# Gates scattered by adding DMAs without merging on VectorE, with zeroing, row order and a scratch layout moved

## The chip, the cores and the metric

The kernel runs on one core of a Trainium2 chip. The metric is the device time of one execution in microseconds; lower is better. Three executions of the kernel before took 3839.47, 3841.73 and 3856.85 us; their median, 3841.73 us, is what the prediction refers to.

## The reference

One inference step of a streaming encoder layer on 512 prompt tokens and 64 sample tokens (576 in all, model width 2048). Everything is float32.

```python
proj = x @ w_in                                  # q | k | v | u
att  = band attention of q, k, v                 # 16 heads x 64, chunks of 64, 8 chunks back, learned bias
ssm  = s5(u)                                     # 64 groups x 16 channels, 64 complex states, then gelu and a gate
mix  = concat(rmsnorm(att), rmsnorm(ssm)) @ w_out
x1   = layer_norm(alpha * x + mix)
x2   = layer_norm(alpha * x1 + peer(x1))

def peer(x):                                     # 8 heads, 128 x 128 experts of one neuron each
    s = scores of two half queries against 128 keys each
    v1, i1 = top_k(s[0], 16); v2, i2 = top_k(s[1], 16)
    top_s, pos = top_k(v1 + v2 (all 256 pairs), 16)
    idx = i1 * 128 + i2 at pos;  g = softmax(top_s)          # 8 x 16 = 128 experts a token
    hid = gelu(x . u_tab[idx]) * g
    return sum over the 128 of hid * v_tab[idx]
```

An expert that two heads of one token choose counts twice: its gates add up.

## The kernel before

**Tokens.** The 576 tokens are five tiles of `TILES`: tile 0 the first 128 prompt tokens, tile 1 the 64 sample tokens, tiles 2 to 4 the other 384 prompt tokens. Tiles 0 and 1 ("A", 192 columns) go through projection, state space, attention, output product and first layer norm ahead of tiles 2 to 4 ("B", 384 columns). All weights come as slabs of 1 MB through a ring of two (`weights`, `slab`, L1595 on TensorE): slabs `N_UA`, `N_VA`, `N_KA`, `N_QA`, then `N_MA` (output product of A) and `N_WA` (queries of the experts), then the same for B, ending with `N_MB` and `N_WB`.

**Experts, by rows.** Tiles 0, 1 and 2 fetch the rows of their experts. `ROWS` is the list of 640 such rows: 192 of `peer_u` and 192 of `peer_v` for tiles 0 and 1, then 128 and 128 for tile 2. GpSimd issues one indirect gather of 1 MB for each (`gather`, L660) into one of five or six slots, and VectorE does one operation on 128 x 2048 elements for each (`one_row`, L1405 for dot products, L1417 for weighted sums). A slot comes free when VectorE has used it. The rows have no place of their own in the program: `rows(n)` on VectorE does the next n of the list, and such calls stand between all of VectorE's other work from tile 0's choice of experts to the end.

**Experts, densely.** Tiles 3 and 4 (256 tokens) multiply with all 16384 experts, in 128 blocks. First half: `ut` blocks of 1 MB times the tokens (TensorE L1936), gelu on ScalarE, stored to `ascr`. Second half: for each block the activations and the gates are read back (`block_in`), VectorE multiplies them (`gated_block`, L1382), and TensorE multiplies with a `peer_v` block of 1 MB and sums over all blocks (L1942). SyncE issues all of these transfers (`experts_in`, `block_in`).

**Gates.** The gates of tiles 3 and 4 must lie in DRAM as a table of 16384 experts by 256 tokens, `gate_scr` (16.8 MB), with zeros wherever a token did not choose an expert. SyncE zeroes the table in the first part of the program from the tile `zG`, with 16 writes of 1 MB (`NZERO // ZPART`), one in each of the first 16 rounds of the state space's loop over `GP` pairs of groups. VectorE chooses the experts of one token tile head by head (`head`, `decode`), turns the logits into gates (`gate`), and then, since an expert can be chosen by several heads, merges: `merge` (L1374) takes for each of the 128 chosen slots the sum of all gates of the token that name the same expert, one operation a slot, so 256 for the two tiles. Every slot of the same expert then holds the same sum, and the order in which they are written doesn't matter. GpSimd writes them with 256 indirect puts (`put_gates`, L672), each with one element for each of the 128 tokens. After each head's 16 puts it waits until all earlier ones of the tile have landed. Puts stand in GpSimd's program behind gathers: from gather `R_PUT[0]` = 348 on, `PUTS` = 3 puts follow each gather. SyncE fetches no gate block before all 256 have landed, and VectorE does all rows up to `R_S` = 450 before the first `gated_block`; the other 190 rows are spread evenly over the second half.

**Before B's attention.** ScalarE copies the state space's outputs out of PSUM and stores them to `yscrB` in 32 pieces; SyncE loads them back as `yB` in one transfer; VectorE adds the skip term (L1489), ScalarE takes the gelu, TensorE and ScalarE make the gates of the state space, VectorE multiplies (L1500), and after a root mean square over TensorE and ScalarE VectorE normalizes (L1505, L1507). Then come 48 units of attention (8 pairs of heads, 3 token tiles, 2 heads). On VectorE a unit is `front` (add the bias and take the minimum of the negative scores, L1216), one row, and `back` (reciprocal L1224 and the diagonal matrix of reciprocals, L1225). TensorE needs that diagonal to turn the unit's probabilities (`turn`, L1721).

The order of the work on VectorE in this part and the order of GpSimd's gathers and puts are written out by hand:

```python
            for v in range(NUB):
                u = NUA + v
                if v + 1 < NUB:
                    front(u + 1)
                rows()
                back(u)
...
                for _ in range(PUTS):
                    if at_put < NT_D * KK and i >= R_PUT[at_put // KK]:
                        put_gates(at_put)
                        at_put += 1
```

## Time and profile before

| | |
|---|---|
| three executions | 3839.47, 3841.73, 3856.85 us |
| the profiled execution | 3853.2 us, its span 3851.4 us |
| busy, TensorE | 3341.0 us (87%) |
| busy, VectorE | 2307.3 us (60%) |
| busy, GpSimd | 1236.1 us (32%) |
| busy, ScalarE | 320.9 us (8%) |
| read and written in HBM | 326 GB/s over the span |

PE is TensorE's matmuls and PEld its weight loads, DVE is VectorE, ACT ScalarE, POOL GpSimd, SP SyncE; an engine's name with a q behind it is its sequencer, where DMAs are issued. L660 is line 660 of the kernel. Most tiles are views of one array, so the trace names them all `arena`; `low` and `acc` are the two halves of PSUM. The granted clock is the share of TensorE's full speed, 1.0 for 2.4 GHz and 0.5 for 1.2 GHz. The DMA share is the mean busy share of the 16 DMA engines. The share of busy time is an average over stretches with different limits, so the rows are read stretch by stretch.

### The profile page before, as it was taken

The numbers are of one execution on the slowest core, as the hardware profiler recorded it, in microseconds if no ns is written. First come the engines' busy times: TensorE is split into PE (matmuls) and PEld (weight loads), VectorE is DVE, ScalarE is ACT, GpSimd is POOL, SyncE is SP. The second block draws the span as 40 slices with busy tenths as digits, with TensorE's granted clock in tenths as the row PEclk, the third lists the DMA queues.
The fourth block names the chain that finished last, engine by engine and source line by source line (L and its number), as shares of the span: only waits on it lengthen the run. The fifth ranks groups of instructions, "written<-read, shape, count | busy, mean of one in ns | idle before, by whom it ended". The sixth has DMA issues, their size and how long they took to land.

```text
span 3851.4 us, 34751 instructions
## 1 busy us (share of the span) xinstructions
PE 3341.0 (87%) x13256; PEld 2289.3 (59%) x13256; DVE 2307.3 (60%) x3582; ACT 320.9 (8%) x810; POOL 1236.1 (32%) x1017
## 2 busy tenths in 40 slices
PE   7789699978866879869999999999607999999998
PEld 6588589535634545545788888888503444444443
DVE  4230220979987666787799997433354557555555
ACT  1111311000002320000100000000000000000000
POOL 2320000122232212232221135677772334444441
PEclk8799899999986669989999999999858999999999
DMA  8975355898996769989998888998679999999995
GB/s 263 329 222 143 128 188 190 278 398 329 344 413 242 256 241 422 416 345 421 389 405 302 318 281 314 347 323 312 222 286 390 413 414 402 414 412 415 413 414 219
DMA packets 323782, 1248.83 MB, mean 324 GB/s; under 512 B 72032, under 2 KB 170880, under 8 KB 188576
## 3 DMA queue, kind: packets, MB, share of 16 engines
q0 software_dynamic: 101760, 676.77, 44.8%
q1 hardware_dynamic: 189120, 556.40, 39.4%
q10 hardware_dynamic: 32736, 13.44, 1.4%
q8 instruction: 106, 1.74, 0.2%
q14 instruction: 60, 0.49, 0.0%
HBM read 1181.80 MB, written 74.10 MB: 326 GB/s over the span
## 4 chain that ended last, share of the span: by engine, by line
PE 36%; DVE 26%; DMA 22%; POOL 9%; issue 4%; SPq 1%; ACT 1%; ACTq 0%; DVEq 0%; POOLq 0%
PE low L1595 13%; DMA arena<-gate_scratch 9%; PE acc L1942 7%; PE low L1942 7%; POOL gate_scratch L672 6%; DVE arena L1405 6%; DVE acc L1417 5%; DMA arena<-in_peer_u,arena 4%; POOL arena L660 3%; DVE arena L1374 2%; DMA arena<-in_peer_v,arena 2%; DMA arena<-in_w 2%; PE low L1721 2%; DMA gate_scratch<-arena 2%; DVE arena L1284 1%
## 5 line engine op out<-in xcount | busy, mean ns | idle before, releaser
L1595 PE MATMUL low<-arena 128*128 128x192 f32 (+1 forms) x4096 | 1068.0, 420 | 99.1 <-DMA arena<-in_w 75.5
L1595 PEld LDWEIGHTS low<-arena 128*128 128x128 f32 x4096 | 740.4, 196 | 375.8 <-DMA arena<-in_w 73.2
L1936 PE MATMUL low<-arena 128*128 128x256 f32 x4096 | 886.0, 380 | 7.4 <-DMA arena<-in_ut 7.4
L1936 PEld LDWEIGHTS low<-arena 128*128 128x128 f32 x4096 | 779.4, 190 | 113.8 <-issue 7.5
L660 POOL DMA_INDIRECT arena<-in_peer_u,arena x320 | 398.8, 1246 | 1171.9 <-DVE arena L1405 829.5
L660 POOL DMA_INDIRECT arena<-in_peer_v,arena x320 | 453.9, 1418 | 942.7 <-DVE acc L1417 549.4
L1942 PE MATMUL acc<-arena 128*128 128x512 f32 x1024 | 473.8, 607 | 188.9 <-DVE arena L1382 188.9
L1417 DVE SCALAR_TENSOR_TENSOR acc<-arena,acc 128x2048 f32<-128x2048 f32 x190 | 447.3, 2354 | 168.9 <-DMA arena<-in_peer_v,arena 139.1
L1405 DVE SCALAR_TENSOR_TENSOR arena<-arena,acc 128x2048 f32<-128x2048 f32 x192 | 436.1, 2285 | 72.4 <-DMA arena<-in_peer_u,arena 68.1
L1942 PEld LDWEIGHTS acc<-arena 128*128 128x128 f32 x1024 | 197.3, 195 | 448.1 <-issue 447.8
L1942 PE MATMUL low<-arena 128*128 128x512 f32 x1024 | 459.8, 592 | 0.0
L1405 DVE SCALAR_TENSOR_TENSOR arena<-arena 128x2048 f32<-128x2048 f32 x128 | 291.4, 2289 | 251.2 <-DMA arena<-in_peer_u,arena 251.2
L672 POOL DMA_INDIRECT gate_scratch<-arena x256 | 299.3, 1169 | 134.7 <-issue 73.7
L1942 PEld LDWEIGHTS low<-arena 128*128 128x128 f32 x1024 | 194.6, 190 | 245.0 <-issue 245.0
L1417 DVE SCALAR_TENSOR_TENSOR arena<-arena 128x2048 f32<-128x2048 f32 x128 | 300.4, 2347 | 5.4 <-DVE arena L1367 0.4
L1382 DVE TENSOR_TENSOR arena<-arena 128x256 f32<-128x256 f32 x128 | 53.9, 424 | 400.6 <-DMA arena<-gate_scratch 400.3
L913 ACT ACTIVATE arena<-low 128x256 f32<-128x256 f32 x128 | 49.2, 384 | 834.0 <-PE low L1936 834.0
L1721 PEld LDWEIGHTS low<-arena 128*128 128x128 f32 x320 | 60.5, 273 | 94.9 <-DVE arena L1225 86.3
L1721 PE MATMUL low<-arena 128*128 128x128 f32 x320 | 76.3, 391 | 45.1 <-DVE arena L1225 38.6
L1280 DVE MAX8 arena<-arena 128x8 f32<-128x128 f32 (+1 forms) x120 | 40.4, 337 | 97.4 <-ACT arena L893 93.9
L1374 DVE SCALAR_TENSOR_TENSOR arena<-arena 128x128 f32<-128x128 f32 x256 | 90.1, 352 | 10.2
L1129 DVE TENSOR_TENSOR arena<-arena 128x256 f32<-128x256 f32 x32 | 15.8, 495 | 119.4 <-PE acc L1642 118.9
(279 smaller groups left out, 1899.0 us busy)
## 6 DMA issues: line engine op xcount, KB each, us to landing
arena<-in_w SPq DMA_DIRECT2D x128, 1024.0 KB, 6.8
arena<-in_ut SPq DMA_DIRECT2D x128, 1024.0 KB, 7.7
arena<-in_peer_v SPq DMA_DIRECT2D x128, 1024.0 KB, 14.6
gate_scratch<-arena SPq DMA_DIRECT2D x16, 1024.0 KB, 9.7
expert_scratch<-arena SPq DMA_DIRECT2D x64, 256.0 KB, 8.7
arena<-expert_scratch SPq DMA_DIRECT2D x128, 128.0 KB, 13.3
arena<-gate_scratch SPq DMA_DIRECT2D x128, 128.0 KB, 16.3
arena<-toeplitz_scratch SPq DMA_DIRECT2D x64, 128.0 KB, 4.6
```

The lines of the kernel that those rows point to most:

```text
L660: pool.indirect_dma_start(out=slot[j], out_offset=None, in_=a["peer_" + kind], in_offset=bass.IndirectOffsetOnAxis(ap=idx[:, t * KK + s:t ...
L672: pool.indirect_dma_start(out=gate_scr, out_offset=bass.IndirectOffsetOnAxis(ap=idxe[:, e:e + 1], axis=0), in_=rowg[NGU + t][:, e % KK:e % ...
L913: nc.scalar.activation(astg[j // 2 % 2][:, j % 2, :], L[j % 4][:, 0:NSD], ACT.Gelu).then_inc(a_out, 1)
L1280: link(nc.vector.max(v[:, 0:8], x))
L1374: link(stt(same, eid[t], eid[t][:, s:s + 1], w_, ALU.is_equal, ALU.mult, accum_out=rowg[t][:, s:s + 1]))
L1382: tt(Wd[j % 4], Wd[j % 4], Gd[j % 4], ALU.mult).then_inc(w_ready, 1)
L1405: stt(slot[j], slot[j], 1.0, x1f[2] if t == 2 else acc[:, :], ALU.mult, ALU.mult, accum_out=dots[:, t * KK + s:t * KK + s + 1]).then_inc(u ...
L1417: stt(held, slot[j], wv_, held, ALU.mult, ALU.add).then_inc(used, 1)
L1595: ins = mm(L[n % 2][:, 0:width], wring[n % 2][:, k, :], rhs(k), start=k == 0, stop=k == KT - 1)
L1721: ins = mm(L[2][:, P * k:P * k + P], S[:, P * k:P * k + P], dg, start=True, stop=True)
L1936: ins = mm(L[j % 4][:, 0:NSD], ud[j % 4][:, k, :], lane(catB, k)[:, P:NB], start=k == 0, stop=k == KT - 1)
L1942: return mm(Yd[t][:, 512 * c:512 * c + 512], Wd[j % 4][:, P * t:P * t + P], vd[j % 4][:, 512 * c:512 * c + 512], start=j == 0, stop=j == E ...
```

## The change

- The merges are gone. A put is now an indirect DMA that adds to what lies in the table (`compute_op=ALU.add`), and its source are the gates themselves (`wts`). The puts of a tile may begin as soon as its `gate` is done (`weighed`). The wait for earlier puts at each head stays.
- The zeroing goes from the first rounds of the state space's loop to the weights of `N_MA` and `N_WA`: 32 writes of 0.5 MB, one behind each of the 32 slabs, from another tile `zG` that VectorE sets after A's attention. VectorE's wait for all zeros moves from the building of `GW` to unit 8 of B's attention.
- Puts: from gather 322, two behind each gather, in place of 348 and three. `R_S` is 470 in place of 450, so 170 rows are left to the second half.
- Rows: fewer of them stand ahead of B's attention (101 done at its start, before 116) and of the layer norms (52 and 50 in place of 55 and 53), more in the choice of experts for tiles 3, 4 and 2 (4, 4 and 3 ahead of each head, in place of 3, 2 and 2).
- `yscrB` has the layout of its reader, one run of 12288 bytes a partition instead of eight of 1536. The same bytes are stored in 64 pieces instead of 32.
- Ahead of B's attention VectorE decodes tile 1 before it waits for `yB`, does the products with the state space's gates without rows between them, and normalizes inside the attention, in unit 3.
- In a unit of B's attention the row comes after `back`.

```diff
-ZPART = 4
+ZPART = 2
...
-R_PUT = [348, 374]
-PUTS = 3
-R_S = 450
+R_PUT = [322, 358]
+PUTS = 2
+R_S = 470
...
-        yscrB = nc.dram_tensor("y_scratch_b", [1024, SL, CB], F32).ap()
+        yscrB = nc.dram_tensor("y_scratch_b", [8, SG, 8, SL, CB], F32).ap()
...
-                if g == 0:
-                    sp.wait_ge(zero_gates, 1)
-                if g < NZERO // ZPART:
-                    sp.dma_start(gate_scr.rearrange("(p k n) o -> p k (n o)", p=P, n=ZCOL)[:, ZPART * g:ZPART * g + ZPART],
-                                 zG.unsqueeze(1).to_broadcast([P, ZPART, ZCOL])).then_inc(gates_zeroed, 16)
...
-            weights(N_MA + 2, 16)
+            sp.wait_ge(zero_gates, 1)
+
+            def zero_part(g):
+                sp.dma_start(gate_scr.rearrange("(p k n) o -> p k (n o)", p=P, n=ZCOL)[:, ZPART * g:ZPART * g + ZPART],
+                             zG.unsqueeze(1).to_broadcast([P, ZPART, ZCOL])).then_inc(gates_zeroed, 16)
+
+            for g in range(16):
+                weights(N_MA + 2 + g, 1)
+                zero_part(g)
             sp.wait_ge(xin_free, 1)
             tokens(1, xinA)
-            weights(N_WA, 16)
+            for g in range(16):
+                weights(N_WA + g, 1)
+                zero_part(16 + g)
...
-            sp.dma_start(yB, yscrB.rearrange("(m p) s c -> p m (s c)", p=P)).then_inc(y_moved[1], 16)
+            sp.dma_start(yB, yscrB.rearrange("g h m s c -> (g h) (m s c)")).then_inc(y_moved[1], 16)
...
                 if e % KK == 0:
-                    pool.wait_ge(merged, t + 1)
+                    pool.wait_ge(weighed, t + 1)
                     pool.wait_ge(gates_zeroed, 16 * (NZERO // ZPART))
                 elif e % TOPK == 0:
                     pool.wait_ge(put[t], 16 * (e % KK))
                 pool.indirect_dma_start(
                     out=gate_scr, out_offset=bass.IndirectOffsetOnAxis(ap=idxe[:, e:e + 1], axis=0),
-                    in_=rowg[NGU + t][:, e % KK:e % KK + 1], in_offset=None).then_inc(put[t], 16)
+                    in_=wts[:, NGU * KK + e:NGU * KK + e + 1], in_offset=None, compute_op=ALU.add).then_inc(put[t], 16)
...
-            rows(20)
+            rows(6)
+            dve.wait_ge(y_done[1], GP)
+            decode(1, rows)
+            rows(8)
             dve.wait_ge(y_moved[1], 16)
...
                 if v + 1 < NUB:
                     front(u + 1)
+                back(u)
                 rows()
-                back(u)
+                if v == 3:
+                    ssm_normed()
                 if v == 8:
+                    dve.wait_ge(gates_zeroed, 16 * (NZERO // ZPART))
                     gate(0)
...
             for h in range(PH):
-                rows(2)
+                rows(4)
                 head(4, h)
                 if h == 2:
                     gate(3)
-                if h >= 3:
-                    merge(3, KK * (h - 3) // 5, KK * (h - 2) // 5)
+                    dve.sem_inc(weighed, 1)
             decode(4, rows)
```

How instructions stand on an engine before and after is shown at three places. The first is VectorE ahead of B's attention. Before, with L1405 the rows, L1489 the skip term, L1299 the start of the decode and L1500 the products with the state space's gates:

```order
L1405 SCALAR_TENSOR_TENSOR arena<-arena,acc 128x2048 x20
L1489 SCALAR_TENSOR_TENSOR arena<-arena 128x384 x4
L1405 SCALAR_TENSOR_TENSOR arena<-arena,acc 128x2048
L1489 SCALAR_TENSOR_TENSOR arena<-arena 128x384 x4
L1405 SCALAR_TENSOR_TENSOR arena<-arena,acc 128x2048
L1299 TENSOR_SCALAR arena<-arena 128x128
```

After the change, where L1400 are the rows, L1333 the last operation of the decode, L1487 the skip term and L1493 the products:

```order
L1400 SCALAR_TENSOR_TENSOR arena<-arena,acc 128x2048 x6
L1304 TENSOR_SCALAR arena<-arena 128x128
...
L1333 TENSOR_TENSOR arena<-arena 128x128
...
L1400 SCALAR_TENSOR_TENSOR arena<-arena,acc 128x2048 x8
L1487 SCALAR_TENSOR_TENSOR arena<-arena 128x384 x8
L1400 SCALAR_TENSOR_TENSOR arena<-arena,acc 128x2048 x2
L1493 TENSOR_TENSOR arena<-arena 128x384 x8
L1206 MEMSET arena 64x2x64
```

The decode now stands ahead of the skip term, and behind it only two rows are left before the attention's first operation (the MEMSET of L1206).

The second is VectorE in two units of B's attention. Before, L1216 is `front` (two instructions), L1405 the row, L1224 and L1225 are `back`:

```order
L1216 ISA arena<-low,arena 128x384
L1216 ISA arena 128x1
L1405 SCALAR_TENSOR_TENSOR arena<-arena,acc 128x2048
L1224 RECIPROCAL arena<-arena 128x1
L1225 TENSOR_SCALAR arena<-arena 128x128
```

After the change, L1219 is `front`, L1227 and L1228 are `back`, L1400 is the row:

```order
L1219 ISA arena<-low,arena 128x384
L1219 ISA arena 128x1
L1227 RECIPROCAL arena<-arena 128x1
L1228 TENSOR_SCALAR arena<-arena 128x128
L1400 SCALAR_TENSOR_TENSOR arena<-arena,acc 128x2048
```

The row has gone from ahead of the diagonal to behind it.

The third is GpSimd where the puts begin. Before, L660 are gathers and L672 puts:

```order
L660 DMA arena<-in_peer_v,arena 128x2048 x23
L672 DMA gate_scratch<-arena 4194304x1 x3
```

After the change, L664 are gathers and L676 puts:

```order
L664 DMA arena<-in_peer_v,arena 128x2048 x131
L676 DMA gate_scratch<-arena 4194304x1 x2
L664 DMA arena<-in_peer_v,arena 128x2048
L676 DMA gate_scratch<-arena 4194304x1 x2
L664 DMA arena<-in_peer_v,arena 128x2048
```

The puts begin 26 gathers earlier and stand two, not three, behind each gather, so they spread over 128 gathers in place of 86.

## Rows read from the trace of the kernel before

**Rows 1.** Windows: start:end, length, PE PEld DVE ACT POOL busy us, PEclk, DMA share, GB/s.

```profile
70.00:165.00 95.00, 61.01 (x453) 48.85 (x451) 25.42 (x51) 16.25 (x57) 29.69 (x41) 0.75 1.03 355
505.00:590.00 85.00, 83.11 (x460) 72.71 (x461) 19.78 (x18) 9.96 (x34) 0.00 (x0) 1.00 0.54 187
...
1185.00:1424.00 239.00, 198.00 (x687) 126.47 (x688) 159.00 (x306) 65.01 (x162) 47.37 (x50) 0.62 0.69 239
1869.00:2755.00 886.00, 885.77 (x4096) 779.08 (x4096) 599.42 (x1351) 57.59 (x137) 403.66 (x350) 1.00 0.89 328
2404.00:2804.00 400.00, 350.77 (x1626) 308.44 (x1624) 137.44 (x106) 19.59 (x51) 288.56 (x236) 0.94 0.84 297
2755.00:2898.00 143.00, 0.00 (x0) 0.00 (x0) 69.21 (x61) 0.45 (x2) 102.16 (x71) 0.52 0.69 258
2898.00:3760.00 862.00, 822.43 (x1882) 359.76 (x1883) 483.65 (x386) 2.13 (x4) 348.81 (x183) 0.98 1.02 409
```

**Rows 2.** Chain of waits, 60 to 300 us (start, us, what).

```profile
97.96 18.09 DMA c_scratch<-arena
...
149.47 11.15 DMA c_scratch<-arena
```

**Rows 3.** DMA issues of the page (engine, count, KB each, median us to landing).

```profile
gate_scratch<-arena SPq DMA_DIRECT2D x16, 1024.0 KB, 9.7
```

**Rows 4.** DMA issues, 500 to 690 us.

```profile
arena<-in_w SPq DMA_DIRECT2D x29, 1024.0 KB, 4.8
```

**Rows 5.** Chain of waits, 1000 to 1260 us.

```profile
1049.78 5.67 ACTq L975
...
1080.05 34.33 DMA arena<-y_scratch_b
```

**Rows 6.** Timeline of VectorE, 1000 to 1240 us (start, us, instruction, count, idle before).

```profile
1054.54 2.29 DVE L1405 SCALAR_TENSOR_TENSOR arena<-arena,acc 128x2048 f32<-128x2048 f32 x1
...
1118.73 2.20 DVE L1489 SCALAR_TENSOR_TENSOR arena<-arena 128x384 f32<-128x384 f32 x4
...
1123.06 0.22 DVE L1299 TENSOR_SCALAR arena<-arena 128x128 uint32<-128x128 uint32 x1
...
1151.10 0.29 DVE L1319 SCALAR_TENSOR_TENSOR arena<-arena 128x128 uint32<-128x128 f32 x1
```

**Rows 7.** Timeline of TensorE, 1020 to 1240 us.

```profile
1119.41 23.54 PE L1595 MATMUL low<-arena 128*128 128x384 f32 x64 [19.61 <-DMA arena<-in_w]
```

**Rows 8.** Timeline of VectorE, 1404 to 1426 us: attention units.

```profile
1410.05 2.28 DVE L1405 SCALAR_TENSOR_TENSOR arena<-arena,acc 128x2048 f32<-128x2048 f32 x1
...
1414.59 0.69 DVE L1216 CUSTOM_DVE_ANT_0 arena<-low,arena 128x512 f32<-128x512 f32 x1 [1.85 <-PE low L1721]
```

**Rows 9.** Timeline of VectorE, 1800 to 1900 us: choice of experts begins.

```profile
1862.08 7.27 DVE L1417 SCALAR_TENSOR_TENSOR acc<-arena,acc 128x2048 f32<-128x2048 f32 x3 [14.62 <-ACT arena L893]
1869.27 0.29 DVE L1280 MAX8 arena<-arena 128x8 f32<-128x128 f32 x1
...
1876.31 7.27 DVE L1417 SCALAR_TENSOR_TENSOR acc<-arena,acc 128x2048 f32<-128x2048 f32 x3 [0.21 <-DVE arena L1284]
```

**Rows 10.** GpSimd's groups, 2404 to 2804 us (busy, mean ns | idle before).

```profile
L672 POOL DMA_INDIRECT gate_scratch<-arena x176 | 215.1, 1222 | 99.9 <-issue 50.6 <-DMA gate_scratch<-arena 49.3
L660 POOL DMA_INDIRECT arena<-in_peer_u,arena x45 | 59.5, 1322 | 13.7 <-issue 13.7
L660 POOL DMA_INDIRECT arena<-in_peer_v,arena x14 | 13.7, 977 | 4.3 <-issue 3.7 <-DVE acc L1417 0.6
```

**Rows 11.** The puts' line (ns min/median/max, first and last start).

```profile
L672 POOL DMA_INDIRECT gate_scratch<-arena x256: 968/973/3038, 2214.0 to 2838.2; - x128
```

**Rows 12.** Timeline of GpSimd, 2600 to 2660 us.

```profile
2598.61 2.63 POOL L672 DMA_INDIRECT gate_scratch<-arena  x1 [0.30 <-issue]
```

**Rows 13.** Timeline of TensorE, first and last products of the second half.

```profile
2898.29 6.05 PE L1942 MATMUL acc<-arena 128*128 128x512 f32 x8 [143.51 <-DVE arena L1382]
...
3826.18 13.90 PE L1942 MATMUL low<-arena 128*128 128x512 f32 x32
```

More of the change, by code:

```diff
@@ L274, in build @@
         idxe = at(FO + 1920, NT_D * KK).bitcast(U32)
-        same = at(FO + 3556, KK)
         sh2 = at(FO + 2176, 256)
@@ L1040, in _ @@
                 scores(t)
-            products(0, 24)
+            products(0, 27)
             gates(3)
-            products(24, 48)
+            products(27, 50)
             gates(4)
-            products(48, 72)
+            products(50, 72)
             gates(2)
@@ L1059, in _ @@
             nc.vector.memset(eps_rms, RMS_EPS)
-            nc.vector.memset(zG, 0.0).then_inc(zero_gates, 1)
             link(nc.vector.memset(ones, 1.0))
@@ L1247, in _ @@
             ins.then_inc(cat_ready, 1)
+            dve.wait_ge(o_done, NUA)
+            nc.vector.memset(zG, 0.0).then_inc(zero_gates, 1)
             dve.wait_ge(rt_done, 2)
@@ L1368, in weighted @@
                 dve.sem_inc(wts_ready, 1)
-            def merge(t, lo, hi_):
-                w_ = wts[:, t * KK:(t + 1) * KK]
-                for s in range(lo, hi_):
-                    link(stt(same, eid[t], eid[t][:, s:s + 1], w_, ALU.is_equal, ALU.mult,
-                             accum_out=rowg[t][:, s:s + 1]))
-                if hi_ == KK:
-                    dve.sem_inc(merged, 1)
-                link.zero()
             def gated_block(j):
@@ L1489, in _ @@
                 ins = stt(ym, uPB[:, m].rearrange("p s c -> p (s c)"), dvec[:, m:m + 1], ym, ALU.mult, ALU.add)
[L1490 to L1496 removed]
+            ins.then_inc(yd_ready, 1)
+            rows(2)
             for m in range(8):
@@ L1500, in _, with ssm_normed @@
                 tt(ym, ym, gtB[m % 2], ALU.mult).then_inc(gated, 1)
-                if m % 2:
-                    rows()
-            rows(2)
-            dve.wait_ge(rt_done, 3)
-            link(nc.vector.reciprocal(rsB, rsB))
-            for m in range(8):
-                ins = stt(tokB[:, m, :].rearrange("p (c s) -> p s c", s=SL), sc_(yB[:, NB * m:NB * m + NB]),
-                          gS[:, m:m + 1], sc_(rsB), ALU.mult, ALU.mult)
-            link(ins)
-            dve.sem_inc(rs_used, 1)
-            dve.sem_inc(cat_ready, 1)
-            link.zero()
+            def ssm_normed():
+                dve.wait_ge(rt_done, 3)
+                link(nc.vector.reciprocal(rsB, rsB))
+                for m in range(8):
+                    ins = stt(tokB[:, m, :].rearrange("p (c s) -> p s c", s=SL), sc_(yB[:, NB * m:NB * m + NB]),
+                              gS[:, m:m + 1], sc_(rsB), ALU.mult, ALU.mult)
+                link(ins)
+                dve.sem_inc(rs_used, 1)
+                dve.sem_inc(cat_ready, 1)
+                link.zero()
             front(NUA)
@@ L1531, in _ @@
             link.zero()
-            rows(55)
+            rows(52)
             for t in range(NGA, NT):
@@ L1535, in _ @@
                 rows(2)
-            rows(53)
+            rows(50)
             dve.wait_ge(keys_in, 48)
@@ L1539, in _ @@
             for h in range(PH):
-                rows(3)
+                rows(4)
                 head(3, h)
@@ L1543, in _ @@
             for h in range(PH):
-                rows(2)
+                rows(4)
                 head(4, h)
```

24 lines of the change are left out of this document (8 added, 16 removed).

## Prediction

> **What bounds the kernel now.** I read the table of windows first [rows 1]. The span falls into stretches with different limits. From 1869 to 2755 us TensorE is busy for 885.8 of 886 us: the dense expert products bound that stretch. From 2755 to 2898 it does nothing for 143 us. From 2898 on it runs the second half (gated products times `peer_v`) with DMA at 409 GB/s and a share of 1.02: TensorE and DMA are both nearly full. The reader should see that a saving on VectorE is worth nothing by itself; it counts only where it makes one of the idle stretches shorter.
>
> What the 143 us wait for stands in GpSimd's queue. The 256 puts (indirect writes of the gates into `gate_scr`) start at 2214.0 and the last is issued at 2838.2 [rows 11]; SyncE fetches no gate block before all have landed, and VectorE first does all rows up to `R_S`. The first product of the second half is at 2898.29 [rows 13], 60 us after the last put. In 2404 to 2804 GpSimd issues 176 puts and 59 gathers [rows 10]: with the idle time before each, a put takes (215.1 + 99.9) / 176 = 1.79 us and a gather (59.5 + 13.7 + 13.7 + 4.3) / 59 = 1.55. A row with three puts is thus 6.9 us of GpSimd's time, and VectorE is busy only 137 of those 400 us [rows 1]: GpSimd is the bound there, and what decides is when it may begin. It begins late because VectorE must first choose the experts and merge the gates of tile 3.
>
> **The change, part by part.** All times are of the profiled execution (3853.2 us, 11.5 above the median of the three runs).
>
> 1. *Zeros out of the first 165 us.* 16 writes of 1 MB leave SyncE's queue [rows 3]. There the DMA share is 1.03 while TensorE is busy 61 of 95 us [rows 1], and the chain twice waits for a 128 KB store, 18.09 and 11.15 us [rows 2]. At most the 16.8 MB go at 409 GB/s: -41. At least nothing, if the 5 MB of the bias table fill the gap. Two stores at about 5 us each instead would give -19: I take -20.
>
> 2. *Zeros in again*, 32 writes of 0.5 MB, each behind a weight slab of `N_MA` and `N_WA` in the same queue. TensorE hides them now: 83 of 85 us busy with DMA at 0.54 [rows 1], and a slab lands in 4.8 us [rows 4]. If that cover fails it costs the same 41 us; I take +5. The wait for `zero_gates` is for one small memset on VectorE, and SyncE has already waited for the later `cat_ready`; the wait moved to unit 8 of the attention finds it long done. Both nothing.
>
> 3. *From the last head of tile 1 to the attention.* VectorE starts 20 rows at 1054.54, ends adding the skip to `yB` at 1120.9 and starts the decode at 1123.06 [rows 6]. The load of `yB` takes 34.33 us [rows 5], and the next slab waits 19.61 us behind it in the queue [rows 7]. Now the decode (28 us, to 1151 [rows 6]) and 14 rows stand ahead of the skip: 1054.5 + 14 + 28 + 21 = 1118, plus 4 us, so the skip is done no earlier than before; but the load is off the path if it shrinks to anything under 30 us, and after the skip the 64 us to the first score at 1185 lose the decode (28), eight rows (18) and the normalization (8, which now stands inside the attention). VectorE's own work would leave 10 us; the chain gelu, gates, sigmoids, squares through ScalarE and TensorE I put at 28. That is -36. ScalarE issues eight more stores per block; one of them stood 5.67 us [rows 5], and the slabs behind wait for it, but they are no longer last. Term: -35, between -10 and -45.
>
> 4. *Row behind the diagonal.* The 48 units take 239 us, 5.0 each, and VectorE is busy for 159 of them, 3.3 each [rows 1]. It does `front`, row, `back`, and then waits for TensorE to turn the scores, up to 1.85 us; the row holds the diagonal up for its 2.28 us [rows 8]. With the diagonal first, TensorE works while VectorE does the row; the unit costs the larger of VectorE's own 3.3 and TensorE's work. TensorE is busy 198 of the 239 us, 4.1 a unit at a granted clock of 0.62 [rows 1]. So between 3.4 (VectorE's own) and 5.0 (as now); I take TensorE's 4.1, 4.2 with what happens where the head pair changes: 202 us, and the normalization's 8 inside. 239 - 210 gives -29; I take -25, between -60 and +10. The Trainium skill (TensorE: Matmul & The Clock Gate, Part 1) has the clock throttled until sustained activity releases it; by that, a busier TensorE would go to 2.4 GHz here and the term would be near -60.
>
> 5. *Fewer rows in front of the two layer norms* (55 to 52, 53 to 50): TensorE's slabs end at the same time as the rows, or later, so nothing.
>
> Together -75: the dense products begin at about 1794 and cannot end before 2680.
>
> 6. *No merges, later rows, earlier puts.* VectorE is at the choice of experts at 1862.08; three rows take 7.27 us and one head 7.0 [rows 9]. Afterwards, from 1787: eight heads with four rows (7.0 + 9.7 each) 134, the decode 29, three more heads 50, a gate and two rows 6. That makes 219, so the first put comes at 2006, instead of 2214 (352 after the start). The 256 merge instructions are the larger part of that difference.
>
> 7. *Two puts a row.* The rows that carry them become 128: 128 x 1.55 + 256 x 1.79 = 657 us if a put that adds costs what a put that writes costs. That is not in the trace. It can't cost less, since the same 128 elements go out. For the upper end I take a held put, 2.63 us where a free one is 0.97 [rows 11, 12]: 1.41 us over today's mean of 1.22 [rows 10]. It is nearest to the plain put, but must read its target too. By the mean, about one put in seven is held today; if nearly twice as many are, that is +0.2 us each, +51. Last put: 2006 + 657 + 51 = 2714. Behind it stand 20 rows to `R_S` = 470 instead of 17 to 450: 60 + 3 x 3.5 = 71. First product of the second half: 2785, well behind 2680, so TensorE is still not the bound. That is 113 earlier than 2898.
>
> 8. *Second half.* It lasts from 2898.3 to 3840.1 [rows 13], 942 us; 862 of it hold 822 us of TensorE [rows 1]. Twenty gathers of 1 MB fewer are 51 us of DMA at 409 GB/s, but only some 60 us of waiting is there to be removed, and the transfers still come in bursts. I take -34, between 0 and -51.
>
> Sum: -113 - 34 = -147, which is 3706 against 3853.2, or **3694 against the median of 3841.7**.
>
> **The rivals.**
> - *The adding put is free* (no +0.2). Nothing in GpSimd's rows says that a queue entry is longer for it. Then 3643. Chance 0.26.
> - *The adding put costs half as much again to issue*, because each element now needs three entries (read, read, write) for two: 0.49 us on 0.97, 125 us instead of 51. That gives 3768. Chance 0.14. The Trainium skill (Collectives: The Full Stack, section The bandwidth ceiling) says that an add in the DMA engine reads two sources and so takes two read descriptors per piece instead of one. No row here shows such a put yet.
> - *The adding put blocks the queue* (the slower side). Puts and gathers are issued into one queue, GpSimd's. If reading each target holds what stands behind it, every put is a held one: 1.4 us more each, 358 us in place of 51, first product at 3092, end 4001. It decides from 0.78 us a put on, where the whole gain of 147 is eaten. For it: the held puts are there now, and after every 16 puts GpSimd waits for them to land, 49.3 us in this stretch [rows 10]; against it: the median put takes 0.97 [rows 11]. Chance 0.11; where it just eats the gain, no change, 0.03.
> - *The head start is smaller*: TensorE's clock stays low in the attention (term 4 at +10) and the zeros aren't hidden (term 2 at +41). That is 71 more: 3765. Chance 0.06.
>
> **How the numbers follow.** The forecast has 0.40. About 0.5% (19 us) is what a measurement of this kernel can tell from no change. The forecast, the free put, the half-dearer one and the smaller head start are all faster: 0.86. No change 0.03, slower 0.11. The range 3600 to 3800 takes in those four cases with their unknown costs and leaves out the blocked queue and the tails.
>
> **What would show it.** Right: first put near 2006, last near 2714, first product of the second half near 2785, dense products from 1794; the `yB` load under 20 us; 4.2 us an attention unit; TensorE's gap between the halves at some 105 us. The mean of a put with the idle time before it against 1.79 us settles the largest term. Wrong: a gather that waits for landed puts, VectorE waiting for rows in the choice of experts before the first put, weight slabs that land later than 5.3 us beside the zeros, or a second half as long as before.

## The result and the profile after

| | kernel before | changed kernel |
|---|---|---|
| median, us | 3849.29 (4 runs, 3839.47 to 3857.92) | 3808.99 (4 runs, 3803.24 to 3810.45) |
| ratio | | 0.9893 (95%: 0.9870 to 0.9915) |
| profiled execution, us | 3853.2 | 3808.97 |
| dense products begin | 1868.7 | 1813.8 |
| first put, last put | 2214.0, 2838.2 | 2029.9, 2815.9 |
| first product of the second half | 2898.3 | 2893.0 |
| second half, us | 942 | 902 |

The kernel is faster by 1.1%, 40 us; forecast were 147. The dense products begin 55 us earlier and the first put 184 us earlier, but the last put only 22 and the second half only 5. TensorE's gap between the halves has become longer, 184 us instead of 143.

The windows of the changed kernel (columns as in [rows 1]), the last four lines being the stretch of the weight slabs of `N_MA` and `N_WA`, B's attention from its first score to its last turn, the gap, and the second half:

```profile
70.00:165.00 95.00, 74.66 (x596) 62.66 (x594) 30.70 (x64) 20.50 (x73) 42.16 (x58) 0.86 0.78 239
505.00:590.00 85.00, 75.46 (x388) 63.76 (x387) 19.78 (x18) 8.66 (x28) 0.00 (x0) 0.96 0.75 225
...
1164.50:1347.40 182.90, 149.54 (x678) 97.77 (x677) 160.27 (x311) 66.10 (x163) 44.96 (x48) 0.82 0.81 300
2709.00:2893.00 184.00, 0.07 (x1) 0.00 (x0) 87.57 (x78) 0.64 (x2) 126.88 (x77) 0.51 0.75 263
2893.00:3795.50 902.50, 886.50 (x2048) 391.39 (x2048) 483.31 (x387) 2.72 (x6) 300.80 (x166) 0.99 0.97 384
```

Against [rows 1]: in the early stretch TensorE is busy for 75 us instead of 61 and DMA has room; from 505 to 590 it is the other way round, TensorE has fallen from 83.11 to 75.46 us though DMA's share is only 0.75; and the attention runs at a granted clock of 0.82 where it was 0.62 (a mean over the two levels, 1.2 and 2.4 GHz).

The puts, by the line view of `gate_scratch` (ns min/median/max, first and last start) and by GpSimd's groups from 2030 to 2816 us (busy, mean ns | idle before):

```profile
L676 POOL DMA_INDIRECT gate_scratch<-arena x256: 1547/1577/3619, 2029.9 to 2815.9; - x128
```

```profile
L676 POOL DMA_INDIRECT gate_scratch<-arena x256 | 456.7, 1784 | 134.0 <-issue 73.8 <-DMA gate_scratch<-arena 60.3
L664 POOL DMA_INDIRECT arena<-in_peer_u,arena x66 | 92.6, 1403 | 20.1 <-issue 20.1
L664 POOL DMA_INDIRECT arena<-in_peer_v,arena x61 | 62.4, 1024 | 20.5 <-issue 16.8 <-DVE acc L1412 3.3 <-DVE acc L1409 0.5
```

The shortest put takes 1547 ns; before, the median was 973 [rows 11]. So it isn't that more puts are held: every put is dearer by 0.6 us. The wait for landed puts, 60.3 us, is what it was over the whole of before's puts (60.9), and the gathers between the puts cost what they did. With its idle time a put takes (456.7 + 134.0) / 256 = 2.31 us where I had taken 1.99.

The DMA issues from 440 to 710 us (count, KB each, median us to landing), and of the page the groups of the weight slabs and of the second half's products (busy, mean ns | idle before, releaser):

```profile
arena<-in_w SPq DMA_DIRECT2D x34, 1024.0 KB, 8.6
gate_scratch<-arena SPq DMA_DIRECT2D x30, 512.0 KB, 9.5
```

```profile
L1589 PE MATMUL low<-arena 128*128 128x192 f32 (+1 forms) x4096 | 1075.4, 422 | 133.5 <-DMA arena<-in_w 86.3
...
L1936 PE MATMUL acc<-arena 128*128 128x512 f32 x1024 | 466.7, 599 | 199.9 <-DVE arena L1377 199.9
```

A weight slab now lands 8.6 us after its issue (4.8 in [rows 4]). TensorE waits for slabs 86.3 us over the whole execution, and 75.5 before; from 440 to 720 us the difference is larger, 8.8 us before and 38.6 after (us, times, longest):

```profile
PE low L1595 <- DMA arena<-in_w: 8.8, 3, 6.9
```

```profile
PE low L1589 <- DMA arena<-in_w: 38.6, 20, 7.8
```

The row of L1936 is the gap: 184 of its 199.9 us lie before the first product, where the first `gated_block` (L1377) waits for the puts and the rows.

The timeline of the changed kernel in `N_MB`, all engines, shows a wait that was not there before:

```profile
1497.63 2.29 DVE L1400 SCALAR_TENSOR_TENSOR arena<-arena,acc 128x2048 f32<-128x2048 f32 x1 [0.19 <-DMA arena<-in_peer_u,arena]
...
1500.07 0.29 DVE L1372 TENSOR_TENSOR arena<-arena 128x128 f32<-128x128 f32 x1
1500.50 1.28 ACT L909 ACT_TABLE_LOAD   x1 [38.37 <-DVEq L1373]
...
1501.79 0.26 ACT L909 ACTIVATE arena<-arena 128x64 f32<-128x64 f32 x1
1501.96 0.84 ACT L720 COPY arena<-low 128x384 f32<-128x384 f32 x2
...
1502.56 4.18 PE L1589 MATMUL low<-arena 128*128 128x384 f32 x6 [20.31 <-ACT arena L720]
```

It is to be read from below. TensorE waits 20.31 us for ScalarE to copy a slab out of PSUM; ScalarE does not, because the gelu of tile 1's dot products (L909) stands ahead of the copy; the gelu has waited 38.37 us for VectorE, which at 1497.63 does row 191 (counted from 0), the last dot product of tile 1, and at 1500.07 the first weights (L1372).

And the load of `yB` (us to landing), 34.33 before [rows 5]:

```profile
DMA to landing us min/median/max: 12.8/12.8/12.8
```

### The profile page after: what moved, and what is told of

It reads as the page before. It is cut to its first block, busy times and chain, and to the rows that moved or that the text cites. A ratio compares the mean times of both kernels' runs of the same rounds, so it can differ in the third digit from the quotient of the medians.

```text
span 3806.8 us, 34274 instructions
## 1 busy us (share of the span) xinstructions
PE 3293.6 (87%) x13256; PEld 2268.5 (60%) x13256; DVE 2213.1 (58%) x3070; ACT 320.3 (8%) x810; POOL 1352.7 (36%) x1017
## 3 DMA queue, kind: packets, MB, share of 16 engines
q0 software_dynamic: 130432, 676.77, 46.3%
## 4 chain that ended last, share of the span: by engine, by line
PE 42%; DVE 21%; DMA 16%; POOL 14%; issue 5%; ACT 1%; SPq 0%; ACTq 0%; DVEq 0%; POOLq 0%
PE low L1589 13%; PE acc L1936 11%; PE low L1936 11%; POOL gate_scratch L676 11%; DMA arena<-in_peer_u,arena 7%; DVE arena L1400 6%; DVE acc L1412 4%; POOL arena L664 3%; DMA arena<-in_w 3%; DMA gate_scratch<-arena 3%; DMA arena<-gate_scratch 1%; DVE arena L1289 1%; PE acc L1663 1%; DVE arena L1286 1%; DVE arena L1287 1%
## 5 line engine op out<-in xcount | busy, mean ns | idle before, releaser
L1589 PE MATMUL low<-arena 128*128 128x192 f32 (+1 forms) x4096 | 1075.4, 422 | 133.5 <-DMA arena<-in_w 86.3
L664 POOL DMA_INDIRECT arena<-in_peer_u,arena x320 | 373.7, 1168 | 1155.0 <-DVE arena L1400 772.2
L664 POOL DMA_INDIRECT arena<-in_peer_v,arena x320 | 438.9, 1372 | 815.9 <-DVE acc L1412 397.4
L1936 PE MATMUL acc<-arena 128*128 128x512 f32 x1024 | 466.7, 599 | 199.9 <-DVE arena L1377 199.9
L676 POOL DMA_INDIRECT gate_scratch<-arena x256 | 456.7, 1784 | 134.0 <-issue 73.8
L1400 DVE SCALAR_TENSOR_TENSOR arena<-arena,acc 128x2048 f32<-128x2048 f32 x192 | 436.0, 2284 | 82.5 <-DMA arena<-in_peer_u,arena 77.7
L1936 PEld LDWEIGHTS acc<-arena 128*128 128x128 f32 x1024 | 196.8, 193 | 449.6 <-issue 449.6
L1400 DVE SCALAR_TENSOR_TENSOR arena<-arena 128x2048 f32<-128x2048 f32 x128 | 292.2, 2290 | 296.3 <-DMA arena<-in_peer_u,arena 295.9
L1936 PE MATMUL low<-arena 128*128 128x512 f32 x1024 | 459.8, 592 | 0.0
L1936 PEld LDWEIGHTS low<-arena 128*128 128x128 f32 x1024 | 194.6, 190 | 244.9 <-issue 244.9
L1377 DVE TENSOR_TENSOR arena<-arena 128x256 f32<-128x256 f32 x128 | 54.0, 424 | 406.2 <-DMA arena<-gate_scratch 405.7
L1715 PE MATMUL low<-arena 128*128 128x128 f32 x320 | 63.1, 338 | 36.2 <-DVE arena L1228 29.7
L720 ACT COPY arena<-low 128x384 f32<-128x384 f32 (+1 forms) x80 | 34.2, 430 | 605.6 <-PE low L1589 583.9
L1219 DVE CUSTOM_DVE_ANT_0 arena<-acc,arena 128x128 f32<-128x128 f32 (+1 forms) x24 | 10.5, 446 | 115.1 <-PE acc L1693 79.5
```

The lines of the kernel that those rows point to most:

```text
L664: pool.indirect_dma_start(out=slot[j], out_offset=None, in_=a["peer_" + kind], in_offset=bass.IndirectOffsetOnAxis(ap=idx[:, t * KK + s:t ...
L676: pool.indirect_dma_start(out=gate_scr, out_offset=bass.IndirectOffsetOnAxis(ap=idxe[:, e:e + 1], axis=0), in_=wts[:, NGU * KK + e:NGU * K ...
L1377: tt(Wd[j % 4], Wd[j % 4], Gd[j % 4], ALU.mult).then_inc(w_ready, 1)
L1400: stt(slot[j], slot[j], 1.0, x1f[2] if t == 2 else acc[:, :], ALU.mult, ALU.mult, accum_out=dots[:, t * KK + s:t * KK + s + 1]).then_inc(u ...
L1589: ins = mm(L[n % 2][:, 0:width], wring[n % 2][:, k, :], rhs(k), start=k == 0, stop=k == KT - 1)
L1715: ins = mm(L[2][:, P * k:P * k + P], S[:, P * k:P * k + P], dg, start=True, stop=True)
```

## The experiments

Each ratio is against the kernel before, run on the same chip. The changed kernel's 3808.99 us is what the edits of it are measured by; the kernel before took 3849 to 3853 us (medians) each time that it ran beside them. In executions of the same code the slabs from 34 to 68 took 263 to 273 us with the zeros between them, and the way from slab 94 to slab 96, over the attention, 232 to 249 us in the changed kernel and the edits of it that leave the row behind, so a difference of some 10 us in one profile is no effect of an edit.

### What a put costs

`plain_put`: the changed kernel, puts that write. It leaves out a part of the reference: of an expert that several heads of a token choose, only one gate is kept.

```diff
-   in_=wts[:, NGU * KK + e:NGU * KK + e + 1], in_offset=None, compute_op=ALU.add)
+   in_=wts[:, NGU * KK + e:NGU * KK + e + 1], in_offset=None)
```

> The changed kernel with one thing taken back: the 256 puts write instead of adding (an expert that two heads of a token choose then keeps only one of its gates; everything else is computed as before). Theory: the adding put itself costs more of GpSimd's time. Then the mean of a put falls from 1.78 us to the 1.17 to 1.22 of the kernel before, with the idle time before it from 2.31 to about 1.79; the stretch from the first to the last put falls from 786 to about 657 us, the last put comes near 2690, the first product of the second half near 2765 and the time is about 3809 - 129 = 3680. Rival: the puts are dear because of where they stand now (beside dense products and gathers, with DMA at a share of 1.02); then they keep their 1.78 us and the time stays at 3809.

3692.66 us, ratio 0.9591 (0.9568 to 0.9614): 116 us faster than the changed kernel. The puts' line and the packets of GpSimd's queue, the software queue (queue: packets, MB, share):

```profile
L676 POOL DMA_INDIRECT gate_scratch<-arena x256: 970/982/3048, 2036.2 to 2700.4; - x128
```

```profile
q0 software_dynamic: 101760, 676.77, 46.0%
```

`add_in_before`: the kernel before, puts that add. Its table holds too much for an expert chosen twice.

```diff
-   in_=rowg[NGU + t][:, e % KK:e % KK + 1], in_offset=None)
+   in_=rowg[NGU + t][:, e % KK:e % KK + 1], in_offset=None, compute_op=ALU.add)
```

> The kernel before with its puts adding (its merged gates are then added once for each slot, so the table holds too much for an expert chosen twice; the rest is computed as before). Theory that the adding put costs more of GpSimd's time: a put rises from 1.17 to about 1.75 us, the stretch of puts from 624 to about 624 + 256 x 0.5 = 755, less what GpSimd's 62 us of waiting for VectorE give back, so the first product of the second half comes 70 to 130 us later than at 2898 and the time is 3920 to 3980. Rival, that the place makes the puts dear: 1.17 us each as now, and 3849.

3959.41 us, ratio 1.0285 (1.0260 to 1.0309): 108 us slower than the kernel before, which took 3851.27 us beside it. The page's rows:

```profile
q0 software_dynamic: 130432, 676.77, 45.4%
...
L672 POOL DMA_INDIRECT gate_scratch<-arena x256 | 419.6, 1639 | 121.2 <-issue 74.4
```

The two runs mirror each other. The place of the puts makes hardly any difference; the addition does, by 0.6 us at the median (0.98 against 1.58 us, 1.6 times) and by 0.47 us (`add_in_before`, 1.64 against 1.17) and 0.54 us (`plain_put`, 1.78 against 1.24) in the mean. The way from the first to the last put is 107 and 122 us longer for it. That is the size of the second rival's price, 0.49 us a put and 125 us.

Its reason isn't shown. With the addition the queue has 130432 - 101760 = 28672 more packets at the same 676.77 MB, 112 for each put. By their sizes in the traces a put that writes goes out as 16 packets of 32 bytes and a put that adds as 128 packets of 4 bytes, one for each element: eight times as many, and not three for two. Whether the packets or the reads of the target make the issue longer, these runs don't separate. The Trainium skill (Collectives: The Full Stack, section The bandwidth ceiling) says that an add in the DMA engine needs two source reads and two read descriptors per piece; no run here counts reads.

`hybrid`: the changed kernel, tile 4's gates merged on VectorE and written, tile 3's added.

```diff
+   in_=(rowg[NGU + 1][:, e % KK:e % KK + 1] if t else wts[:, NGU * KK + e:NGU * KK + e + 1]),
+   in_offset=None, **({} if t else {"compute_op": ALU.add}))
...
-   dve.sem_inc(weighed, 1)
+   if h >= 3:
+       merge(4, KK * (h - 3) // 5, KK * (h - 2) // 5)
```

> The changed kernel with tile 4's gates merged on VectorE as in the kernel before (128 merges between the heads of tile 2) and put by writing; tile 3's 128 puts still add. Theory: the second 128 puts fall from 1.97 to about 1.4 us, the last put comes 70 us earlier, near 2745, and the first product of the second half near 2822, since VectorE's 55 us of merges fit where it waits for gathers (it waits 381 us in the stretch of puts); time about 3740. Rival: the merges hold up VectorE's rows, so the gathers wait for slots as they did before (62 us) and the stretch shortens by under 20 us; time 3790 to 3815.

3776.62 us, ratio 0.9818 (0.9785 to 0.9852): 32 us faster than the changed kernel, between the two expectations. GpSimd's groups from 2031 to 2781 us:

```profile
L677 POOL DMA_INDIRECT gate_scratch<-arena x256 | 395.5, 1545 | 130.5 <-issue 74.4 <-DMA gate_scratch<-arena 56.2
L665 POOL DMA_INDIRECT arena<-in_peer_v,arena x62 | 63.6, 1026 | 52.9 <-DVE acc L1423 36.9 <-issue 15.5 <-DVE acc L1420 0.5
```

The puts gave back 61 us of busy time, but the gathers now wait 36.9 us for VectorE's rows, which now have the merges between them.

### Where the zeros go

`zero_att`: the changed kernel, the zeros behind the pair loads of A's attention, from 357 us on. VectorE's setting of `zG`, which the first of them waits for, goes ahead of A's attention as well.

```diff
             for m in range(3, NPAIR):
                 pair_in(0, m)
+                for g in range(*((0, 7), (7, 14), (14, 20), (20, 26), (26, 32))[m - 3]):
+                    zero_part(g)
...
-                weights(N_MA + 2 + g, 1)
-                zero_part(g)
...
+            for q in (2, 3):
+                dve.wait_ge(ca_stored[q], 16 * GP // 4)
+            nc.vector.memset(zG, 0.0).then_inc(zero_gates, 1)
```

> The changed kernel with the 32 zeroing writes taken from between the weight slabs of N_MA and N_WA to behind the pair loads of A's attention (310 to 390 us). Theory: the slabs from 34 to 66 fall from 14.5 to 10.3 us a pair, because nothing stands before them in SyncE's queue, and the first row on VectorE comes at 704 - 40 = 664; what follows moves with it, so the dense products begin near 1774 and the time is about 3770. Rival: the 16.8 MB cost 41 us wherever they stand; then A's attention ends some 40 us later, the first row stays near 704 and the time at 3809. In between: the attention's start and end are not changed, but later waits (DMA at 0.9 and more from 705 on) eat the gain, and the dense products begin at 1790 to 1810.

3773.24 us, ratio 0.9806 (0.9780 to 0.9833): 36 us faster than the changed kernel. Slabs 34 to 68 take 221 us (263 in the changed kernel, 222 before), and a slab lands in 4.8 us (DMA issues from 440 to 710 us):

```profile
arena<-in_w SPq DMA_DIRECT2D x38, 1024.0 KB, 4.8
```

A's attention pays some of it: slab 34 begins at 461, against 445 to 452 in runs without the zeros there.

`zero_act`: the same zeros at the same slabs, but from ScalarE's queue.

```diff
-                weights(N_MA + 2 + g, 1)
-                zero_part(g)
...
                 nc.scalar.copy(mixA[:, i, TS:TS + NA], src[:, 0:NA]).then_inc(slab_out, 1)
...
+                act.dma_start(gate_scr.rearrange("(p k n) o -> p k (n o)", p=P, n=ZCOL)[:, ZPART * g:ZPART * g + ZPART],
+                              zG.unsqueeze(1).to_broadcast([P, ZPART, ZCOL])).then_inc(gates_zeroed, 16)
```

> The changed kernel with each of the 32 zeroing writes issued by ScalarE, from its own DMA queue, after the copy of the slab it stood behind; no other move. Theory one, order in the queue: a slab's transfer waits behind the zeros ahead of it in the same queue, and in a queue of its own it lands in the 4.8 us of before, so the first row comes at about 664 and the time is near 3770. Theory two, shared engines: slab and zeros share the DMA engines at 409 GB/s whichever queue they come from, so a slab takes 4.8 + 1.3 = 6.1 us where the ring leaves 5.2, the first row comes at 664 + 32 x 0.9 = 693 or later, and the time stays within 12 us of 3809.

3802.8 us, ratio 0.9885 (0.9862 to 0.9908): 6 us faster than the changed kernel by the medians, while the intervals of the two ratios overlap for the most part. From 440 to 710 us:

```profile
arena<-in_w SPq DMA_DIRECT2D x35, 1024.0 KB, 6.6
gate_scratch<-arena ACTq DMA_DIRECT2D x30, 512.0 KB, 7.3
```

Slabs 34 to 68 take 250 us, and the first row starts at 693.9. So of the 41 to 50 us that the zeros cost in this stretch, 28 stay when they have a queue of their own, the sharing of the engines, and 13 to 23 go with SyncE's queue: theory two for the larger part. The Trainium skill (DMA: Bandwidth & Descriptors, section Issuing engines are not separate DMA queues) says that transfers issued by ScalarE and SyncE run on the same 16 DMA engines and interleave, and that issuing from several engines saves only the time to issue. The 28 us that stay agree with the first. The second differs from what is measured here: the slab's time from issue to landing fell as well, from 7.3 to 8.6 us in the six profiles with the zeros in SyncE's queue to 6.6 us.

### The row and the diagonal

`row_front` takes the move back in the changed kernel, `row_behind_in_before` makes it in the kernel before and nothing else.

```diff
-                rows()
                 back(u)
+                rows()
```

> The changed kernel with one thing taken back: in each unit of B's attention the row stands ahead of the diagonal again. Theory: the order alone is what made the attention shorter; with the row first TensorE waits for the diagonal, its granted clock falls from 0.83 to about 0.63 in this stretch and the scores and turns become a third longer, so the 192 us of the attention become about 246. The rows would then be done 54 us earlier relative to the slabs, so the 20 us that TensorE waits in N_MB (for ScalarE's gelu behind row 192) would go again, and the dense products begin 30 to 40 us later, at about 1845 to 1855; time 3840 to 3850. Rival: the attention is shorter because the skip and the decode no longer stand just ahead of it and the yB load is shorter; then it stays near 192 us and the time near 3809.

3881.28 us, ratio 1.0075 (1.0043 to 1.0107): 72 us slower than the changed kernel, slower than the kernel before.

> The kernel before with one thing of the change: the row behind the diagonal. Theory: the attention falls from 246 to about 190 us at a granted clock of about 0.83; then the rows are behind the slabs, TensorE waits some 20 us in N_MB, and the dense products begin at about 1869 - 36 = 1833, the first put as much earlier; time about 3815. Rival: without the other parts of the change VectorE does not keep up with TensorE and the attention stays over 230 us; time within 10 us of 3849.

3783.18 us, ratio 0.9821 (0.9800 to 0.9842): 26 us faster than the changed kernel. The windows from the first score to the last turn, and VectorE's largest wait in them (us, times, longest), first of `row_front`:

```profile
1173.60:1417.20 243.60, 193.44 (x678) 122.84 (x677) 165.69 (x313) 66.17 (x163) 45.98 (x49) 0.63 0.67 232
...
DVE arena L1219 <- PE low L1715: 74.2, 45, 3.1
```

and of `row_behind_in_before`:

```profile
1175.30:1359.00 183.70, 152.33 (x677) 99.48 (x677) 161.47 (x314) 66.27 (x163) 45.98 (x49) 0.80 0.86 316
...
DVE arena L1216 <- PE low L1721: 17.3, 14, 3.0
```

The same in the kernel before is 247 us at 0.62, and in the changed kernel 183 us at 0.82 (above):

```profile
1175.20:1422.40 247.20, 197.07 (x677) 125.26 (x677) 166.76 (x316) 66.18 (x163) 47.37 (x50) 0.62 0.69 241
```

The order is worth 60 to 64 us in either kernel, and VectorE's work is the same in all four (160 to 167 us busy): with the row behind, VectorE sets the pace, and TensorE's turns hold it up for 17 us in place of 74. Which of the two, the order or the clock that rose with it, gives how much, these runs don't separate. One part of both expectations missed: `row_behind_in_before` has no 20 us wait in `N_MB`, and `row_front` kept it (20.2 us); the first came out 32 us faster than expected and the second over 30 us slower. The next run tells why.

### The new wait in N_MB

`gelu_later`: the changed kernel, the gelu of tile 1's dot products moved back in ScalarE's program.

```diff
-            slabs_out(N_MB, 8, mixB, NB)
-            activated(1)
-            for i in range(8, 16):
-                out_of(N_MB + i, mixB[:, i, :], L[i % 2][:, 0:NB])
+            slabs_out(N_MB, 16, mixB, NB)
+            activated(1)
```

> The changed kernel with ScalarE's gelu of tile 1's dot products moved from behind the eighth slab of N_MB to behind the sixteenth. Theory: the 20.3 us that TensorE waits between slab 105 and 106 are this gelu's wait for row 192 on VectorE, in the way of the copies of the slabs; they go, VectorE's 39.8 us of waiting for TensorE ahead of the layer norms halve, the dense products begin 20 us earlier at 1794, the first put near 2010, and the time is about 3789. Rival: the wait moves (the gathers are behind by then, or the dense products wait for the choice of experts), and the time stays within 8 us of 3809.

3795.96 us, ratio 0.9843 (0.9810 to 0.9876): 13 us faster than the changed kernel; in the profile TensorE's largest wait from 1455 to 1560 us (us, times, longest) is now

```profile
PE low L1774 <- ACT arena L720: 0.6, 1, 0.6
```

so the 20.3 us are gone. In this execution slab 96 began 11 us later than in the changed kernel's profile, ahead of the edit, and the dense products 11 us earlier (1803.1). Why the wait came with the change: between the last head of tile 1 and the attention VectorE did 31 rows beside the decode's (20 + 2 + 3 + 4 + 2) and now does 16 (6 + 8 + 2). Row 191 stands 15 rows further back against the slabs, whatever the attention takes. In `row_front`, with the same 16 rows, TensorE waits 20.2 us as well; in `row_behind_in_before`, with 31, row 191 is done at 1464 and no such wait is left. Counted from the start of slab 96, row 191 is done after 135 us in the two kernels with 16 rows and after 87 and 88 us in the two with 31, with the row ahead or behind.

### The two smaller terms

`rs450`: the changed kernel with `R_S` = 450.

> The changed kernel with R_S = 450 as in the kernel before, so that 20 rows move from ahead of the first gated block into the second half. Theory: behind the last put VectorE does some 22 rows at 3.5 us each, and that, not the landing of the puts, sets the first product; with 20 fewer it comes some 55 us earlier, near 2838. In the second half DMA is at a share of 0.97 to 0.98 and 20 rows cost the 40 us that the two traces differ by (942 against 902); so the time falls by about 18, to 3791. Rival: the landing of the puts and the first gate block need longer than that, and the second half grows by the whole 40 us or more; then the time is 3805 to 3850.

3794.52 us, ratio 0.9845 (0.9821 to 0.9870): 14 us faster than the changed kernel. The first product comes 26.0 us after the last put (2848.8 after 2822.8; 77.1 in the changed kernel), and the second half takes 942 us again. By the line of its products (first and last start) and the puts' line:

```profile
L1936 PE MATMUL acc<-arena x1024: 592/592/1193, 2848.8 to 3776.2; 128*128 128x512 f32 x171
```

```profile
L676 POOL DMA_INDIRECT gate_scratch<-arena x256: 1547/1578/3678, 2034.7 to 2822.8; - x128
```

So the rows behind the last put did set the first product, and 20 of them cost 51 us there and 40 in the second half.

`layout_in_before`: the kernel before with the new layout of `yscrB` alone.

> The kernel before with the new layout of y_scratch_b alone (64 stores instead of 32, the load in its reader's order); decode, skip and rows stay in the order of before. Theory: the load falls from 34.3 to about 13 us and slab 94 starts some 20 us earlier, but VectorE waited only 0.9 us for yB in the kernel before, so the attention does not begin earlier and the time stays within 8 us of 3850. Rival: the load is what the state space's chain waits for, and the attention begins 10 to 20 us earlier; time 3830 to 3840.

3856.95 us, ratio 1.0012 (0.9997 to 1.0027): no change. The load falls from 34.33 [rows 5] to 17.3 us, slab 94 begins 18 us earlier (1100.9), and the attention doesn't: VectorE, with the rows and the decode in front of the skip, is not waiting for `yB`.

### Together

`combo` is the changed kernel with the edits of `zero_att`, `gelu_later` and `rs450`; `combo_hybrid` adds that of `hybrid`.

> The changed kernel with three of the edits together: zeros in A's attention, the gelu of tile 1 behind the sixteenth slab of N_MB, R_S = 450. Theory: the three act at different places, so the gains add: 3809 - 36 - 15 - 18 = 3740. Rival: what TensorE gains ahead of the dense products meets the same GpSimd queue, so only the latest of the gains counts, and the time is over 3765.

3743.76 us, ratio 0.9716 (0.9689 to 0.9743).

> As the run before, and tile 4's gates merged on VectorE and put by writing. Theory: the 32 us that this gave by itself come on top: about 3705, the fastest so far that computes all of the reference. Rival: with the rows further forward VectorE's merges hold up the gathers, and it is within 10 us of the run before.

3716.99 us, ratio 0.9637 (0.9598 to 0.9676). Of the two, the puts' lines:

```profile
L673 POOL DMA_INDIRECT gate_scratch<-arena x256: 1547/1578/3697, 1964.5 to 2760.8; - x128
```

```profile
L674 POOL DMA_INDIRECT gate_scratch<-arena x256: 962/1560/3064, 1985.8 to 2742.8; - x128
```

The first put comes 65 and 44 us earlier than in the changed kernel, the last 55 and 73. `combo_hybrid` is 92 us faster than the changed kernel, and the fastest of these that computes all of the reference. The gains add up: 36, 13 and 14 us by themselves make 63, `combo` has 65; of `hybrid`'s 32 another 27 come on top, 12 short of the expected 3705.

## Why the prediction was wrong

The direction was right; the size, -147, was not, and neither the 3694 nor the range up to 3800 held the time. By the steps, forecast and measured:

| step | forecast | measured | from |
|---|---|---|---|
| 1. zeros out of the first 165 us | -20 | -26 | slab 34: 470.6, now 444.8 |
| 2. zeros in at `N_MA`, `N_WA` | +5 | +41 | slab 68: 693.0, now 707.8 |
| (between: slabs 68 to 92) | 0 | +5 | slab 92: 1079.0, now 1098.9 |
| 3. to the attention | -35 | -41 | first `front`: 1185.5, now 1164.5 |
| 4. row behind the diagonal | -25 | -54 | slab 96: 1439.8, now 1364.7 |
| 5. N_MB to the dense products | 0 | +20 | 1868.7, now 1813.8 |
| dense products begin | -75 | -55 | |
| 6. from there to the first put | 212 us | 216 us | before 345 |
| 7. first to last put | 708 us | 786 us | before 624 |
| behind the last put | 71 us | 77 us | before 60 |
| 8. second half | -34 | -39 | 942, now 902 |

The forecast of step 6 is 2006 - 1794 here; the 219 us of the prediction count from VectorE's rows at 1787. The 1185 us that step 3 calls the first score is the first `front`; TensorE's first score is at 1175.2. In the five other runs with the zeros in SyncE's queue behind the same slabs, step 1 is -18 to -21 and step 2 +45 to +50, so the two are known to some 10 us.

**Step 7 failed first, by 78 us.** "It is nearest to the plain put" was the choice, and it was wrong: I looked for the price in puts that are held in the queue, and took +0.2 us. Every add costs 0.6 us more to issue, held or not. The rival that counts queue entries (0.49 us on 0.97, 125 us in all) had the size, with 0.14 of the chance; that an add has three entries for a write's two is not shown. Its 3768 would have been 41 us short, by the other steps. `plain_put` shows the size of it: with writing puts, 664 us from the first to the last (657 without the extra in the forecast), 122 fewer than with adding ones. That its 3692.66 us lies beside the forecast of 3694 is chance, as steps 2, 4 and 5 miss there too and cancel in part.

**Step 2 failed by 36 us or more: the cover was not there.** The prediction's own sign of it came, slabs that land later than 5.3 us. I read cover from DMA's share of 0.54 [rows 1]. What counts is the ring: `weights` fetches slab n only when slab n - 2 is used up, two slabs take 10.3 us, so a slab has 5.2 us to land and took 4.8 [rows 4]. That leaves 0.4 us a slab, and half a megabyte of zeros takes some 1.3 (an estimate, at 409 GB/s): 0.9 us short, 29 us over 32 slabs, which is near the 28 that `zero_act` measured. The rest came with the order in SyncE's queue. The other 46% of DMA's time lay where nothing could use it. The bound of 41 us was near, but it is made up differently, and that it fits is in part luck. `zero_att`, where the slabs take 221 us again, shows the cost from the other side.

**Step 5 failed by 20 us.** "Nothing" was right for the rows it spoke of, and overlooked an engine: ScalarE's gelu waits for a row that VectorE now does later than the slab behind it. What is late next was asked of VectorE and TensorE, and not of ScalarE.

**Step 4 was right in its mechanism and too small, -54 for -25.** I took TensorE's busy time at the old clock, 4.1 us a unit, for the new pace. The clock did not stay: 0.62 became 0.82, and a unit came to 3.8 us (183 / 48), of which VectorE is busy for 3.3. The figure near -60, which the text gives by the Trainium skill (TensorE: Matmul & The Clock Gate, Part 1), was the better one; the trace agrees with it in direction, 0.62 to 0.82, and `row_behind_in_before` has -63. What in TensorE's work let the clock rise, no run here shows.

Steps 1, 3, 6 and 8 hold within 6 us in this profile. `layout_in_before` bears out the part of step 3 by which the load of `yB` matters only once the skip waits for it. The slower rival, a blocked queue, did not come: the gathers cost what they did.

What was made of it as a whole: without its one moved row the changed kernel is slower than the kernel before (1.0075), and the row alone is worth more than all of it (0.9821). All the rest of the change costs 29 us together (3881.28 against 3851.79): what it saves is less than what the adds (116 us by `plain_put`) and the zeros between the slabs (36 us by `zero_att`) take.

## What to carry to other kernels

In this kernel the cover for a transfer was the slack of the ring that it passes, interval less landing time (0.4 us a slab), and not the idle share of the DMA engines (46%). An operation that the trace doesn't have is best priced by a run of its own: `add_in_before` is one argument changed in the kernel before. The nearest row is a poor price, since it is the row without the new work. When a stretch is shortened, list for every engine which position in the work it waits for there; one that was always early can be the next wait.

## What the runs showed of the hardware

- An indirect put of 128 elements of 4 bytes is issued in 0.97 to 0.98 us when it writes and in 1.56 to 1.58 us when it adds, in both kernels. The one that adds goes out as 128 packets of 4 bytes, the other as 16 of 32 (`plain_put`, `add_in_before`).
- The order of two operations on VectorE moved TensorE's mean granted clock in B's attention between 0.62 and 0.82 and the stretch between 247 and 183 us, with VectorE as busy as before.
- Moving the 16.8 MB of zeros from SyncE's queue to ScalarE's gave back 13 to 23 of 41 to 50 us in the stretch of the slabs; a slab beside them lands in 6.6 us instead of 7.3 to 8.6, against 4.8 alone (`zero_act`, `zero_att`). What that is worth to the whole execution is within the noise.
